# The depthwise convolution's products moved from GpSimd to VectorE in a hybrid decoder step on eight cores

## The chip, the cores and the metric

The kernel runs on the 8 cores of one Trainium2 chip, the same program on each. The metric is the device time in microseconds (us) of the slowest core.

## The reference, cut to what matters

```python
xn = rmsnorm(x, g1)                               # x: 512 prompt rows and 8 sample rows, 1024 wide, float32
q, k, v, glu, gates = split(xn @ w_in)            # 3 head groups x 8 heads x 64
q, k = rmsnorm(q), rmsnorm(k)                     # per head
a, b = split(glu); u = a * sigmoid(b)
A = softmax_combined(dilated_attention(q, k, v)) @ w_attn_out
c = depthwise_conv(u, width=31) + conv_b          # 31 taps back in time, for each channel
C = silu(layernorm(c over channels)) @ w_conv_out
h = x + (sigmoid(g_A) * A + sigmoid(g_C) * C) @ w_o
y = h + relu(rmsnorm(h) @ w_ff1) ** 2 @ w_ff2
# also returned: the new keys and values, the last inputs of the convolution,
# and the sample caches, most of whose rows are copied unchanged
```

## The kernel before, in words

Each core owns 64 prompt rows and one sample row (ROWS = 65) and goes through all the weights. They come from memory as 76 chunks of 1 MB (128 partitions x 2048 float32) in the order of the list ORDER, whose index is the chunk's number here. Chunks 0 to 5, 7 and 9 are GLU (eight tiles of 128 channels). Q chunks are 6, 8, 10, 12, 14 and 16. The twelve KV chunks are 11, 13, 15, 17, 19 and 21 to 27. Gates are 18, 20 and 28 to 33. The attention's projection (ATTN) is 34 and 35, the convolution's (CONV) 36 to 39, w_o (MERGE) 40 to 43, the channel mixer 44 to 75.

A GLU chunk is multiplied as float32. Every other chunk is split: ScalarE copies it to `w_high` (`split_high`, L732), VectorE subtracts to get `w_low` (`split_low`, L936), and TensorE runs three products, x_high and x_low on w_high (L539 and L540, or L571 and L572), then x_high on w_low (L544 or L576). A chunk needs a buffer `w_raw`, one of 3 `w_high` and one of 2 `w_low`.

Every engine runs one list in order. For each chunk number e (both engines first wait until TensorE has finished chunk e):

- ScalarE: `jobs(e)`, then `split_high(e + 3)`, which waits for chunk e + 3 to land, then `later(e)`. For a KV chunk `jobs` makes the squares of k (L790) and copies v (L798), and `later` makes the inverse root (L736, L738). TensorE uses the squares in the middle of chunk e + 1 (`k_mean`, L610).
- VectorE: `jobs(e)`, then `split_low(e + 2)`, then `later(e)`: for a KV chunk `k_feat` (L1097), which reads the accumulator of chunk e and frees it; after chunk 16 the normed queries (L1091); after chunk 19 the first scores are scaled (L1110) once ScalarE has made their exponentials (L898); at the end of `later` stands one tile sum of the convolution (L1137) where e is in CONV_SUM_AT.
- TensorE: chunk e with short jobs amid it and behind it. Behind chunk 17 it transposes the queries (L585), behind chunk 19 it makes the first scores (L693). There are four accumulator banks for the chunks; the first half of chunk 23 (KV 7) reuses the bank that `k_feat` of chunk 21 (KV 5) frees.
- SyncE: `load(c)` sends chunk c, once its buffer is free: for a buffer that held a split chunk, when `w_low` of that chunk is made. With four buffers chunk c waits for chunk c - 4. From chunk 21 on there is a fifth buffer, `w_raw_products`, which lies over the convolution's products, so that its first load waits for all eight tile sums (`conv_sum`, KT = 8). From chunk 31 on there is a sixth. Behind each of the loads 4 to 32 SyncE sends one of 29 cache copies (memory to memory, 256 KB most of them, L479).
- GpSimd: for each of the 8 tiles the convolution's products (L1192): u in windows of 16 and of 15 taps times the taps, 64 rows x 31, into two buffers by turns. VectorE then sums each tile over the taps.

The layer norm's mean and variance are made by TensorE (L623): 8 products of the ones matrix with a channel tile each, 96 columns wide, behind chunks 23 and 25.

The two lines of tables that matter most:

```python
COPY_AT = 4                                   # copies behind the loads 4 to 32
CONV_SUM_AT = [4, 5, 7, 8, 9, 11, 12, 13]     # VectorE's tile sums, by chunk number
```

Of the kernel before, what the change touches and what calls it, by code (L numbers as in the profile page):

```python
# [83 lines left out]
ORDER += [(ATTN, 0, 0), (ATTN, 1, 0), (CONV, 0, 0), (CONV, 0, 1), (CONV, 1, 0), (CONV, 1, 1)]  # L84
# [41 lines left out]
CONV_MEAN_AT, CONV_VAR_AT, CONV_ACT_AT = KV_AT[7], KV_AT[9], KV_END + 4  # L126
# [65 lines left out]
def build_step(nc, weights, xt, x_own, consts, norm1_gain, params, q_gain, cache_k, cache_v, state, y, k_out, v_out, u_out,  # L192
               k_copy, v_copy, state_copy):
    ctx = ExitStack()
    with ctx:
# [161 lines left out]
        c_tiles = c_all[:, 0:KT * ROWS].rearrange("p (k c) -> p k c", k=KT)  # L357
        c_sq_tiles = c_sq[:, 0:KT * ROWS].rearrange("p (k c) -> p k c", k=KT)
# [1009 lines left out]
```

## Time and profile before

| what | us |
|---|---|
| median of 3 runs (346.16 to 359.97) | 347.28 |
| the profiled execution | 340.82 |
| its span, first to last instruction, slowest core | 339.0 |
| spans of the eight cores | 334.8 to 339.0 |
| TensorE busy in the span | 309.1 |
| VectorE busy | 249.1 |
| ScalarE busy | 202.4 |
| GpSimd busy | 71.3 |

The rows show one profiled execution on its slowest core. Its time is 1.8 us more than its span (what lies around it) and 6.5 us under the median of the runs. Times count from the span's start.

### The profile page before, as it was taken

Reading aid. Unit: us, or ns where it says so; the run is one execution under the profiler, and the core shown is the slowest. Engines: PE = TensorE matmul, PEld = TensorE weight load, DVE = VectorE, ACT = ScalarE, POOL = GpSimd, SP = SyncE. Lnnn points to the kernel's source line nnn. Section 1 sums busy time; section 2 is a strip of 40 time slices with the busy share of each in tenths; the row PEclk is TensorE's granted clock in tenths of the full one; section 3 lists DMA queues with packets and bytes.
Section 4 is the critical chain, followed back from the end, with each engine's and each line's share of the span. In section 5 each row is a group of like instructions: output and inputs, shape, how many; then the busy total and the mean of one; then the engine's idle time right before and its main releaser. Section 6 shows DMA issues by size and latency. Waiting matters only on the chain.

```text
span 339.0 us, 4757 instructions; the slowest of 8 cores (334.8 to 339.0 us)
## 1 busy us (share of the span) xinstructions
PE 309.1 (91%) x1839; PEld 234.2 (69%) x1839; DVE 249.1 (73%) x217; ACT 202.4 (60%) x237; POOL 71.3 (21%) x49
## 2 busy tenths in 40 slices
PE   0897869987669999999999999999999999999996
PEld 0787757876658889999998767556556655555543
DVE  1575798897798966428157666999788898787775
ACT  3233433633666646645546767787679977776761
POOL 2003177999592500200220200000000000000000
PEclk9999997999799999999999999999999999999999
DMA  5999998999977999999497467799999999999951
GB/s 128 321 331 311 300 262 300 222 268 271 291 271 234 264 235 287 275 197 329 144 258 262 147 221 276 259 300 328 354 323 329 339 338 360 337 342 347 342 198 33
DMA packets 16481, 92.67 MB, mean 273 GB/s; under 512 B 2278, under 2 KB 4647, under 8 KB 6474
## 3 DMA queue, kind: packets, MB, share of 16 engines
q1 hardware_dynamic: 14844, 89.47, 83.9%
q10 hardware_dynamic: 1102, 1.76, 2.5%
q0 software_dynamic: 512, 1.13, 1.0%
q8 instruction: 15, 0.25, 0.4%
q14 instruction: 8, 0.07, 0.1%
HBM read 91.22 MB, written 8.06 MB: 293 GB/s over the span
## 4 chain that ended last, share of the span: by engine, by line
PE 60%; DMA 17%; DVE 12%; issue 4%; ACT 3%; SPq 3%; ACTq 1%; DVEq 0%
DMA w_raw<-weights 13%; PE ps L576 10%; PE ps L571 9%; PE ps L572 9%; DVE w_low L936 8%; PE ps L544 6%; PE ps L539 5%; PE ps L540 5%; PE ps L524 4%; DMA xn<-xt 4%; PE ps L631 2%; PE ps L693 2%; DVE xn L955 1%; PE ps L610 1%; ACT w_high L732 1%
## 5 line engine op out<-in xcount | busy, mean ns | idle before, releaser
L936 DVE TENSOR_TENSOR w_low<-w_raw,w_high 128x2048 fp32r<-128x2048 f32 x50 | 125.2, 2508 | 8.5 <-ACT w_high L732 5.8
L732 ACT ACTIVATE w_high<-w_raw 128x2048 fp32r<-128x2048 f32 x50 | 95.5, 1912 | 29.3 <-DMA w_raw<-weights 23.4
L1192 POOL TENSOR_TENSOR prod<-u,par 128x1024 f32<-128x1024 f32 (+1 forms) x16 | 47.7, 3016 | 39.9 <-DVE u L961 28.4
L539 PE MATMUL ps<-x_high,w_high 128*128 128x258 f32 x192 | 49.6, 294 | 2.9 <-ACT q_sq L754 2.9
L540 PE MATMUL ps<-x_low,w_high 128*128 128x258 f32 x192 | 48.3, 288 | 0.0
L539 PEld LDWEIGHTS ps<-x_high,w_high 128*128 128x128 f32 x192 | 37.0, 193 | 3.7 <-ACT q_sq L754 3.2
L540 PEld LDWEIGHTS ps<-x_low,w_high 128*128 128x128 f32 x192 | 37.2, 194 | 0.3
L524 PE MATMUL ps<-xn,w_raw 128*128 128x158 f32 x224 | 32.8, 304 | 2.3 <-ACT glu_sig L768 1.2
L524 PEld LDWEIGHTS ps<-xn,w_raw 128*128 128x128 f32 x224 | 31.1, 191 | 3.7 <-issue 3.0
L544 PE MATMUL ps<-x_high,w_low 128*128 128x258 f32 x192 | 27.6, 287 | 3.7 <-DVE w_low L936 3.7
L544 PEld LDWEIGHTS ps<-x_high,w_low 128*128 128x128 f32 x192 | 25.3, 193 | 4.1 <-DVE w_low L936 4.1
L571 PE MATMUL ps<-w_high,h_high 128*65 128x512 f32 x64 | 25.5, 398 | 0.5 <-DVE h_low L940 0.5
L571 PE MATMUL ps<-w_high,hid_high 128*65 128x512 f32 x64 | 25.2, 394 | 0.1
L572 PE MATMUL ps<-w_high,h_low 128*65 128x512 f32 x64 | 25.2, 393 | 0.0
L572 PE MATMUL ps<-w_high,hid_low 128*65 128x512 f32 x64 | 25.2, 393 | 0.0
L936 DVE TENSOR_TENSOR w_low<-w_raw_products,w_high 128x2048 fp32r<-128x2048 f32 x10 | 22.9, 2288 | 1.8 <-ACT w_high L732 1.4
L571 PE MATMUL ps<-w_high,x_high 128*65 128x512 f32 x56 | 22.9, 410 | 0.0
L572 PE MATMUL ps<-w_high,x_low 128*65 128x512 f32 x56 | 22.0, 394 | 0.0
L732 ACT ACTIVATE w_high<-w_raw_products 128x2048 fp32r<-128x2048 f32 x10 | 19.1, 1913 | 3.1 <-DMA w_raw_products<-weights 1.7
L790 ACT ACTIVATE sq<-ps 128x258 f32<-128x258 f32 x12 | 4.6, 385 | 25.9 <-PE ps L544 25.9
L936 DVE TENSOR_TENSOR w_low<-w_raw_x_low,w_high 128x2048 fp32r<-128x2048 f32 x8 | 18.3, 2282 | 2.0 <-PE ps L576 2.0
L736 ACT ACTIVATE rstd<-ps,stat 128x258 f32<-128x258 f32 x14 | 6.6, 474 | 20.0 <-PE ps L610 13.1
(172 smaller groups left out, 489.2 us busy)
## 6 DMA issues: line engine op xcount, KB each, us to landing
w_raw<-weights SPq DMA_DIRECT2D x57, 1024.0 KB, 10.5
w_raw_products<-weights SPq DMA_DIRECT2D x10, 1024.0 KB, 11.4
w_raw_x_low<-weights SPq DMA_DIRECT2D x8, 1024.0 KB, 9.0
xn<-xt SPq DMA_DIRECT2D x4, 516.0 KB, 9.6
k_copy<-cache_k SPq DMA_DIRECT2D x8, 256.0 KB, 13.0
v_copy<-cache_v SPq DMA_DIRECT2D x8, 256.0 KB, 16.8
k_copy<-cache_k SPq DMA_DIRECT2D x4, 255.5 KB, 9.8
v_copy<-cache_v SPq DMA_DIRECT2D x4, 255.5 KB, 14.4
```

The costliest lines, as they stand in the source:

```text
L524: mm = pe.matmul(acc(GLU, n, tile)[:, 0:GLU_N], w[:, k, tile, :], x, start=k == 0, stop=k == KT - 1)
L539: pe.matmul(out, w_high[:, k, tile, :], x_high[:, x_set, k, :], start=k == 0, stop=False)
L540: pe.matmul(out, w_high[:, k, tile, :], x_low[:, x_set, k, :], start=False, stop=False)
L544: mm = pe.matmul(out, w_low[:, k, tile, :], x_high[:, x_set, k, :], start=False, stop=k == KT - 1)
L571: pe.matmul(out, rows_high[:, k0 + k, :], w_high[:, k, :], start=first and k == 0, stop=False)
L572: pe.matmul(out, rows_low[:, k0 + k, :], w_high[:, k, :], start=False, stop=False)
L576: mm = pe.matmul(out, rows_high[:, k0 + k, :], w_low[:, k, :], start=False, stop=last and k == 3)
L631: mm = pe.matmul(out[:, 0:P], v_tok[:, i % 2, n // 2, n % 2, :], probs_t[:, n * P:(n + 1) * P], start=n == 0, stop=n == 2 * G - 1)
L693: mm = pe.matmul(scores_ps[:, g * KEYS:(g + 1) * KEYS], q_blk[:, g, p, :], k_feat[:, p % 2, g, 0:KEYS], start=True, stop=True)
L732: act.activation(high[s % HIGH][:, :], raw[b][:, :], ACT.Copy).then_inc(high_done, 1)
L936: dve.tensor_tensor(low[s % LOW][:, :], raw[RAW_BUFFER[c][0]][:, :], high[s % HIGH][:, :].bitcast(F32), ALU.subtract).then_inc(low_done, 1)
L1192: pool.tensor_tensor(prods[n % 2][:, :, t0:t0 + taps], windows(u[:, n, u0:u0 + OWN], taps), by_tap, ALU.mult).then_inc(prod_done, 1)
```

## The change

VectorE makes the products itself, in one buffer: a product of 16 taps, one of 15, and the sum behind them, at the end of `later(e)` for e in the new CONV_SUM_AT. GpSimd loses its loop. VectorE also adds the eight channel tiles for the layer norm (`c_sum`), so that mean and variance are one product of 65 columns each. The fifth buffer comes at chunk 23. The cache copies go behind loads 4 to 12, one each, and 15 to 24, two each. The projections are reordered: chunks 34 to 39 are CONV 0 and 0, CONV 1, ATTN 0, CONV 1, ATTN 1. The sigmoid of the convolution comes one chunk sooner.

```diff
-ORDER += [(ATTN, 0, 0), (ATTN, 1, 0), (CONV, 0, 0), (CONV, 0, 1), (CONV, 1, 0), (CONV, 1, 1)]
+ORDER += [(CONV, 0, 0), (CONV, 0, 1), (CONV, 1, 0), (ATTN, 0, 0), (CONV, 1, 1), (ATTN, 1, 0)]
...
-CONV_MEAN_AT, CONV_VAR_AT, CONV_ACT_AT = KV_AT[7], KV_AT[9], KV_END + 4
+CONV_MEAN_AT, CONV_VAR_AT, CONV_ACT_AT = KV_AT[7], KV_AT[9], KV_END + 3
...
-COPY_AT = 4
-CONV_SUM_AT = [4, 5, 7, 8, 9, 11, 12, 13]
+COPIES_BEHIND = {c: 1 for c in range(4, 13)}
+COPIES_BEHIND.update({c: 2 for c in range(15, 25)})
+CONV_SUM_AT = [6, 8, 10, 12, 13, 15, 17, 19]
...
-RAW_MORE = (21, 31)
+RAW_MORE = (23, 31)
...
-                if COPY_AT <= c < COPY_AT + len(copies):
-                    dst, src = copies[c - COPY_AT]
+                for _ in range(COPIES_BEHIND.get(c, 0)):
+                    dst, src = copies[sent]
                     sp.dma_start(dst, src).then_inc(copied, 16)
+                    sent += 1
...
-                    src, ready = (c_all, c_bias) if kind == "c_mean" else (c_sq, c_sq_done)
-                    pe.wait_ge(ready, 1)
-                    for k in range(KT):
-                        mm = pe.matmul(out[:, 0:LN_N], ones, src[:, k * ROWS:k * ROWS + LN_N], start=k == 0, stop=k == KT - 1)
-                    close_aux(job, mm)
+                    pe.wait_ge(c_sum_done, 1 if kind == "c_mean" else 2)
+                    close_aux(job, pe.matmul(out[:, 0:ROWS], ones, c_sum[:, 0 if kind == "c_mean" else 1, :], start=True, stop=True))
...
                 if e in CONV_SUM_AT:
                     t = CONV_SUM_AT.index(e)
+                    dve.wait_ge(u_done, t + 1)
+                    if t:
+                        dve.wait_ge(conv_sum, t)
+                    for t0, taps, u0 in ((0, EVEN_TAPS, ODD_N), (EVEN_TAPS, ODD_TAPS, 0)):
+                        by_tap = chan[:, t, t0:t0 + taps].unsqueeze(1).broadcast_to([P, OWN, taps])
+                        dve.tensor_tensor(prod[:, :, t0:t0 + taps], windows(u[:, t, u0:u0 + OWN], taps), by_tap,
+                                          ALU.mult).then_inc(prod_done, 1)
                     dve.wait_ge(prod_done, 2 * (t + 1))
-                    dve.tensor_reduce(c_tiles[:, t, 0:OWN], prods[t % 2][:, :, :], AX.X, ALU.add).then_inc(conv_sum, 1)
+                    dve.tensor_reduce(c_tiles[:, t, 0:OWN], prod[:, :, :], AX.X, ALU.add).then_inc(conv_sum, 1)
...
+                    dve.tensor_reduce(c_sum[:, 0, :], c_tiles.rearrange("p k c -> p c k"), AX.X, ALU.add).then_inc(c_sum_done, 1)
+                if e == CONV_MEAN_AT + 1:
+                    dve.wait_ge(c_sq_done, 1)
+                    dve.tensor_reduce(c_sum[:, 1, :], c_sq_tiles.rearrange("p k c -> p c k"), AX.X, ALU.add).then_inc(c_sum_done, 1)
```

VectorE's rows from `k_feat` of chunk 15 to the first normed queries, before. `k_feat`, `kv_new` and `c_all` are tiles of the keys, the sample's keys and values, and the convolution's sums; the numbers behind names are buffers.

```order
L1097 SCALAR_TENSOR_TENSOR k_feat<-ps,par,rstd 128x258
L1103 COPY kv_new<-k_feat 128x3
L1104 COPY kv_new<-v_feat 128x3
L994 TENSOR_REDUCE stat<-q_sq 65x8
L936 TENSOR_TENSOR w_low_56<-w_raw_51,w_high_54 128x2048
```

And with the change:

```order
L1095 SCALAR_TENSOR_TENSOR k_feat<-ps,par,rstd 128x258
L1101 COPY kv_new<-k_feat 128x3
L1102 COPY kv_new<-v_feat 128x3
L1141 TENSOR_TENSOR prod<-u,par 128x64x16
L1141 TENSOR_TENSOR prod<-u,par 128x64x15
L1144 TENSOR_REDUCE c_all<-prod 128x64
L989 TENSOR_REDUCE stat<-q_sq 65x8
L931 TENSOR_TENSOR w_low_56<-w_raw_51,w_high_54 128x2048
```

The sixth tile of the convolution now stands between `k_feat` of chunk 15 and the sum of the queries' squares; before, all eight sums were done by chunk 13.

VectorE's rows at chunk 19, from the first scores on, before:

```order
L936 TENSOR_TENSOR w_low_57<-w_raw_products,w_high_54 128x2048
L1097 SCALAR_TENSOR_TENSOR k_feat<-ps,par,rstd 128x258
L1108 RECIPROCAL stat<-stat 128x1
L1110 TENSOR_SCALAR score<-score,stat 128x768
L936 TENSOR_TENSOR w_low_56<-w_raw_50,w_high_55 128x2048
```

And with the change:

```order
L931 TENSOR_TENSOR w_low_57<-w_raw_50,w_high_54 128x2048
L1095 SCALAR_TENSOR_TENSOR k_feat<-ps,par,rstd 128x258
L1106 RECIPROCAL stat<-stat 128x1
L1108 TENSOR_SCALAR score<-score,stat 128x768
L1141 TENSOR_TENSOR prod<-u,par 128x64x16
L1141 TENSOR_TENSOR prod<-u,par 128x64x15
L1144 TENSOR_REDUCE c_all<-prod 128x64
L931 TENSOR_TENSOR w_low_56<-w_raw_51,w_high_55 128x2048
```

The eighth tile, on whose sum the fifth buffer's first load waits, is the last thing that VectorE does for chunk 19.

SyncE's rows from load 21 to load 24, before (`w_raw_50` to `w_raw_52` and `w_raw_49` are the four buffers; the copies are the caches'):

```order
L450 DMA w_raw_products<-weights 128x2048
L479 DMA k_copy<-cache_k 16x4096
L450 DMA w_raw_50<-weights 128x2048
L479 DMA k_copy<-cache_k 16x4096
L450 DMA w_raw_51<-weights 128x2048
L479 DMA k_copy<-cache_k 16x4096
L450 DMA w_raw_52<-weights 128x2048
```

And with the change:

```order
L448 DMA w_raw_50<-weights 128x2048
L478 DMA v_copy<-cache_v 16x4096 x2
L448 DMA w_raw_51<-weights 128x2048
L478 DMA v_copy<-cache_v 16x4096 x2
L448 DMA w_raw_products<-weights 128x2048
L478 DMA v_copy<-cache_v 16x4096 x2
L448 DMA w_raw_52<-weights 128x2048
```

The load that waits for the eight sums is now number 23, with loads 24 and later queued behind it on SyncE.

## Rows read from the trace of the kernel before

**Rows 1.** Page, part 2: the span in 40 slices of 8.5 us, busy tenths.

```profile
PE   0897869987669999999999999999999999999996
DMA  5999998999977999999497467799999999999951
```

**Rows 2.** Stretches: busy us of each engine, granted clock, DMA share, GB/s.

```profile
core 0: us, PE busy (x) PEld busy (x) DVE busy (x) ACT busy (x) POOL busy (x), PEclk, DMA share, GB/s
30.00:57.00 27.00, 22.19 (x136) 19.03 (x137) 24.67 (x20) 9.70 (x12) 14.77 (x6) 0.94 0.98 292
57.00:63.00 6.00, 6.00 (x36) 4.37 (x35) 3.25 (x3) 3.52 (x6) 6.00 (x3) 1.00 0.73 199
63.00:99.00 36.00, 29.27 (x186) 24.91 (x184) 31.54 (x16) 19.46 (x23) 31.85 (x12) 0.95 0.99 288
99.00:108.00 9.00, 7.25 (x48) 6.16 (x49) 8.62 (x5) 3.19 (x6) 3.52 (x2) 1.00 0.56 178
108.00:150.00 42.00, 42.00 (x325) 39.09 (x323) 27.75 (x40) 24.68 (x39) 7.21 (x10) 1.00 0.99 257
168.00:215.00 47.00, 46.61 (x329) 37.22 (x328) 29.46 (x36) 31.60 (x43) 4.45 (x7) 1.00 0.69 224
215.00:320.00 105.00, 104.02 (x483) 61.37 (x482) 89.46 (x59) 82.80 (x71) 0.00 (x0) 1.00 1.00 336
```

**Rows 3.** VectorE's timeline: start us, us, line, operation, tiles.

```profile
16.78 3.27 DVE L955 SCALAR_TENSOR_TENSOR xn<-xn,gain,rstd 128x258 f32<-128x258 f32 x8 [1.82 <-ACT rstd L738]
...
30.69 7.15 DVE L955 SCALAR_TENSOR_TENSOR xn<-xn,gain,rstd 128x258 f32<-128x258 f32 x8
...
42.73 4.04 DVE L940 TENSOR_TENSOR x_low<-xn,x_high 128x2064 fp32r<-128x2064 f32 x1 [0.36 <-ACT x_high L773]
...
94.30 6.39 DVE L936 TENSOR_TENSOR w_low<-w_raw,w_high 128x2048 fp32r<-128x2048 f32 x1
...
101.01 2.20 DVE L1137 TENSOR_REDUCE c_all<-prod 128x64 f32<-128x1984 f32 x1
103.14 4.48 DVE L936 TENSOR_TENSOR w_low<-w_raw,w_high 128x2048 fp32r<-128x2048 f32 x2
...
130.11 0.62 DVE L1110 TENSOR_SCALAR score<-score,stat 128x768 f32<-128x768 f32 x1
...
140.89 0.70 DVE L1143 TENSOR_TENSOR c_all<-c_all,par 128x520 f32<-128x520 f32 x1
```

**Rows 4.** Page, part 5: groups; busy us, mean ns of one | idle before.

```profile
L936 DVE TENSOR_TENSOR w_low<-w_raw,w_high 128x2048 fp32r<-128x2048 f32 x50 | 125.2, 2508 | 8.5 <-ACT w_high L732 5.8
...
L936 DVE TENSOR_TENSOR w_low<-w_raw_products,w_high 128x2048 fp32r<-128x2048 f32 x10 | 22.9, 2288 | 1.8 <-ACT w_high L732 1.4
```

**Rows 5.** TensorE's timeline: first matmuls of chunks 16 and 18, then around chunk 23.

```profile
104.70 0.39 PE L571 MATMUL ps<-w_high,x_high 128*65 128x512 f32 x1
...
114.41 0.42 PE L571 MATMUL ps<-w_high,x_high 128*65 128x512 f32 x1
...
138.02 0.60 PE L610 MATMUL ps<-sq,cst 128*128 128x258 f32 x2
...
141.55 1.50 PE L631 MATMUL ps<-probs_t,v_tok 128*128 128x128 f32 x12
...
149.34 1.92 PE L623 MATMUL ps<-c_all,cst 128*128 128x96 f32 x16
151.10 1.49 PE L693 MATMUL ps<-k_feat,q_blk 128*128 128x256 f32 x6
```

**Rows 6.** ScalarE's timeline: w_high of chunk 22, squares of chunk 21.

```profile
125.10 1.92 ACT L732 ACTIVATE w_high<-w_raw 128x2048 fp32r<-128x2048 f32 x1 [0.24 <-DMA w_raw<-weights]
...
134.68 0.39 ACT L790 ACTIVATE sq<-ps 128x258 f32<-128x258 f32 x1 [2.51 <-PE ps L544]
```

**Rows 7.** SyncE's queue: the load of chunk 23.

```profile
112.54 0.33 SPq L450 DMA_DIRECT2D w_raw<-weights  x1
```

**Rows 8.** The weight loads (L450): from issue to landing.

```profile
DMA to landing us min/median/max: 4.7/10.5/20.3
```

More of the change, by code:

```diff
@@ L139 @@
 GATE_AT = S_SCORES_AT + 1
-MERGED_T_AT = (AT[CONV, 1, 0], AT[MERGE, 0, 0])
+MERGED_T_AT = (AT[CONV, 1, 1], AT[MERGE, 0, 0])
 BEHIND[MERGED_T_AT[0]] += [("merged_t", 0)]
@@ L271, in build_step @@
         PROD0 = at
-        prod_0, at = place("prod_0", [P, OWN, CW], F32, at)
+        prod, at = place("prod", [P, OWN, CW], F32, at)
         at = PROD0 + 2 * 4 * D
         s_prod, at = place("s_prod", [P, KT, CW], F32, at)
-        LN_N = 96
-        c_all, at = place("c_all", [P, KT * ROWS + LN_N - ROWS], F32, at)
+        c_all, at = place("c_all", [P, KT * ROWS], F32, at)
         glu_sig, at = place("glu_sig", [P, 2, GLU_N], F32, at)
@@ L355, in head_columns @@
             return bass.AP(a.tensor, a.offset, [a.ap[0], [step, PAIRS]])
[L357 to L358 removed]
+        c_tiles = c_all[:, :].rearrange("p (k c) -> p k c", k=KT)
+        c_sq_tiles = c_sq[:, :].rearrange("p (k c) -> p k c", k=KT)
         raw_full = [sem(f"raw_full{i}") for i in range(len(raw))]
@@ L468, in _ @@
             sp.dma_start(by_tile(raw[0])[:, :, 1, :], first[:, :, 1, :]).then_inc(raw_full[0], 16)
+            sent = 0
             for c in range(1, CHUNKS):
@@ L475, in _ @@
                     sp.dma_start(par[:, :], params).then_inc(par_in, 16)
-                if COPY_AT <= c < COPY_AT + len(copies):
-                    dst, src = copies[c - COPY_AT]
+                for _ in range(COPIES_BEHIND.get(c, 0)):
+                    dst, src = copies[sent]
                     sp.dma_start(dst, src).then_inc(copied, 16)
+                    sent += 1
+            assert sent == len(copies)
             for n in range(2):
@@ L1026, in jobs @@
                     dve.tensor_reduce(one(S_MIN, HEADS), aux(("s_scores", 0))[0:HEADS, 0:S_ALL + G], AX.X, ALU.min).then_inc(s_min, 1)
+                if kind == CONV and half == 1:
+                    gate_conv(n)
                 if kind == ATTN:
@@ L1030, in jobs @@
                     dve.tensor_tensor(a_tok[:, cols], acc(ATTN, n)[0:ROWS, :], gates[n][:, 0, :], ALU.mult).then_inc(a_gated, 1)
-                if kind == CONV and half == 1:
-                    gate_conv(n)
-                    merge(n)
+                    if n == 0:
+                        merge(0)
+                if e == AT[ATTN, 1, 0]:
+                    merge(1)
                 for i in range(2):
@@ L1167, in _ @@
             pool.memset(s_q[:, :, :, :], 0.0).then_inc(zero_done, 1)
-            pool.memset(c_all[:, KT * ROWS:], 0.0).then_inc(zero_done, 1)
             def query_gain(g):
@@ L1176, in _ @@
             pool.wait_ge(par_in, 16)
-            for n in range(KT):
-                pool.wait_ge(u_done, n + 1)
-                if n == 1:
-                    pool.wait_ge(x_low_done, 1)
-                if n >= 2:
-                    pool.wait_ge(conv_sum, n - 1)
-                if n == KT - 1:
-                    pool.wait_ge(gain_in, 16)
-                    pool.tensor_scalar(gain_q[:, :], gain_q[:, :], -1.0 / E ** 0.5, None, ALU.mult).then_inc(gain_done, 1)
-                    query_gain(0)
-                for t0, taps, u0 in ((0, EVEN_TAPS, ODD_N), (EVEN_TAPS, ODD_TAPS, 0)):
-                    by_tap = chan[:, n, t0:t0 + taps].unsqueeze(1).broadcast_to([P, OWN, taps])
-                    pool.tensor_tensor(prods[n % 2][:, :, t0:t0 + taps], windows(u[:, n, u0:u0 + OWN], taps), by_tap,
-                                       ALU.mult).then_inc(prod_done, 1)
+            pool.wait_ge(gain_in, 16)
+            pool.tensor_scalar(gain_q[:, :], gain_q[:, :], -1.0 / E ** 0.5, None, ALU.mult).then_inc(gain_done, 1)
+            query_gain(0)
             pool.wait_ge(u_new, 1)
```

17 lines of the change are left out of this document (8 added, 9 removed).

## The prediction, made before the change was run

> **What bounds the kernel now.** First the slices of the page [rows 1], TensorE against DMA. TensorE has gaps only in the first third; DMA has its gaps later. The table of stretches puts numbers on it [rows 2]. From 30 to 108 us TensorE idles 27 - 22.19 in the first stretch, 36 - 29.27 in the third, 9 - 7.25 in the fourth: 13.3 us. DMA is at 0.98 and 0.99 there, except from 57 to 63 (0.73) and 99 to 108 (0.56). From 108 to 215 TensorE has no gap to speak of, while DMA idles in part (0.69 from 168 to 215) since the buffers are full. From 215 on both are full. So a microsecond that TensorE gains before 108, or work taken off it after, passes through to the end, and one that it loses does too: the loads behind are released by buffers that TensorE's progress frees. The 13.3 us are the most that an earlier start of the KV stage can bring.
>
> Then VectorE's timeline [rows 3], for what holds TensorE early on. The same eight `xn` operations take 3.27 us without GpSimd's products beside them and 7.15 with them; `x_low` takes 4.04; one `w_low` takes 6.39 where two take 4.48 once GpSimd has stopped. The tile sum of the same time takes 2.20 as everywhere.
>
> **The change part by part.** Work costs come from rows, the times at which things happen from following the four lists of the engines one after another.
>
> *GpSimd's products go.* Over the 50 `w_low` of ordinary buffers the mean is 2508 ns, over ten late ones 2288 [rows 4]: 50 x 0.22 = 11.0 us of slowing. With `xn` (3.9) and `x_low` (4.04 against about 2.3: 1.7) VectorE gets 16.6 us back, all before 112.
>
> *VectorE makes the products.* An element costs (2.29 - 0.70) / (2048 - 520) = 1.04 ns by the `w_low` and the 520-element operation [rows 3, 4], so 1.15 us for 1024 elements and 1.08 for 960: 2.2 a tile, 17.8 for eight. With its 2.20 sum and the wait between, a tile is a block of 4.45 us at the end of `later`. In total VectorE breaks even. In place it doesn't: the early stage is freed and chunks 6 to 19 get the blocks.
>
> *The lead up to chunk 16.* `x_high` and `x_low` come 3.9 us sooner, the `w_low` of chunk 6 no longer waits, and chunks 8 to 13 are sent sooner. DMA was full, so arrivals gain the idle share from 57 to 63 (0.27 x 6 = 1.6 us) and the two copies that no longer stand behind loads 13 and 14. What does a copy cost? A load and a copy are 1.31 MB: 5.1 us at the 257 GB/s of 108 to 150, 4.55 at the 288 of 63 to 99; a load alone takes 1.05 MB / 336 = 3.1 [rows 2]. So a copy costs 1.4 to 2.0; I take 1.7. The walk gives chunk 11 done about 3 us sooner, chunk 13 about 9 (it no longer waits for ScalarE to free the accumulator late), and chunk 16 begins near 94 instead of 104.70 [rows 5]: a lead of 10 to 11.
>
> The Trainium skill (SBUF — State Buffer, "A bandwidth-pool intuition that's wrong") gives some 358 GB/s between HBM and one core; the 336 here agree roughly. By that figure a copy, read and written, is 0.52 MB / 358 = 1.5 us, an estimate, and my sum below would come out 1 to 2 us smaller.
>
> *What eats the lead.* Copies: by the landing of chunk 22 the new list has 23 copies ahead of it (9 and 14), the old one 18. Five more are 5 x 1.7 = 8.5 us; the idle shares that can be filled are 1.6 and 0.44 x 9 = 4.0. So chunk 22 lands about 2.9 us later than before, 128.0 instead of 125.1 [rows 6], though everything else wants it sooner. Chunk 18 lands near 98.6. ScalarE stands in `split_high(18)` till then and its copy ends at 100.5; only then come the inverse root (0.9) and VectorE's `k_feat` of chunk 15, at 101.9. Behind that now stands a block of 4.45 (106.6 with `kv_new`), then the queries' sum 0.6, `w_low` 2.3 and the normed queries, on which TensorE waits behind chunk 17. Chunk 18 begins near 111.3 instead of 114.41: lead 3. Chunk 17's block comes before the last query copies (121.9), so the first scores start there instead of 124.0: lead 2.
>
> *Chunk 23.* Its load left at 112.54 [rows 7] and now waits for the eighth tile. ScalarE waits for chunk 22 (128.0), copies it (129.9), makes the root (130.8) and the exponentials (132.3); VectorE scales the scores by 133.1, where it was done at 130.7 [rows 3], and needs its block: 137.6. From issue to landing is 4.7 at best and 10.5 in the median [rows 8]; the queue has run empty, so I take 5.5: 143. ScalarE, in order, stands in `split_high(23)` till 144.9, so the squares of chunk 21, at 134.68 before [rows 6], come at 145, and TensorE's `k_mean` amid chunk 22 near 145.3 instead of 138.02 [rows 5]. Then the two copies behind load 23 (3.4) and load 24 (3.1): 149.5, `w_high` 151.4, root 152.3, `k_feat` of chunk 21 152.8, which frees the bank for chunk 23. Chunk 23 began at 143.0 and now begins 9.8 later. Queued behind the held load are loads 24 to 26; waiting for VectorE's block are `w_low` of chunk 22 and all of ScalarE's later steps.
>
> *Mean and variance.* Sixteen matmul records from 149.34 to 151.10 [rows 5] become two of the same kind, 0.22 us: 1.5 off TensorE, twice. VectorE gets two sums of 520 elements, 0.7 to 1.0 each; they lie in its idle time (27.75 busy of 42, [rows 2]). They cost nothing while TensorE doesn't wait for `w_low`.
>
> With the first of the two, chunk 24 begins near 160.9 instead of 152.6: 8.3 late.
>
> *Order of the projections.* From 168 to 215 TensorE idles 0.4 us, waiting for the attention's low part at its first projection; CONV first hides this. The two gatings on VectorE have a chunk each as cover. 0.4 at most.
>
> **The sum.** +8.3 at chunk 24, less 1.5 (variance) and 0.4: +6.4 on the profiled 340.8, which is 347.2. The runs' median is 1.019 times that execution, so 353.8 on its scale. Bounds of the copy: at 1.4 chunk 22 lands at 126.5 and the end comes 2 us sooner (+4.3), at 2.0 2 us later (+8.5). The landing of chunk 23 at 4.7 or 7 after its issue: -0.8 or +1.5. So +3 to +10, 350 to 358.
>
> **The rivals.** A measurement of this kernel can tell about 2% from no change, 7 us.
>
> *The lead is kept.* If the copies fit into DMA time that I count as full, and chunk 23 lands before ScalarE asks for it, TensorE keeps much of the 10 us, and the 3.4 us come on top: -6 to -13, middle 338. For it: DMA idles elsewhere, and chunk 22's `w_high` waited only 0.24 us for its landing, with some 9 us until TensorE used it. Against: 257 GB/s at a share of 0.99.
>
> *A wash.* ScalarE isn't held by chunk 22, the exponentials end before VectorE has its second `w_low` done, and the block ends at 133 instead of 137.6. Chunk 23 lands at 138.5, chunk 24 near 145, chunk 24 begins about 3 late, and the 1.9 us pay for most of it: +1, 348. The Trainium skill (Perfetto Trace Analysis, on work that either engine can do) advises taking work off a saturated VectorE and warns that GpSimd shares a port with it; the 31.54 of 36 us busy with 16.6 us of slowing [rows 2, 4] show both sides of that here.
>
> *Starved for longer (the slower side).* The same mechanism, deeper: if the load of chunk 23 leaves after 142, ScalarE is held at 23, 24 and 25 in turn, each of the last two with two copies ahead of it (6.5 us a chunk against the 5.8 to 6.3 that TensorE takes for a KV chunk), and no step catches up. Chunk 24 begins 14 late: +12, 359. It decides from 4 us of further delay on, which copies at 2.0 and a few waits of VectorE would make.
>
> That the additions and the sooner products do nothing at all is excluded by the rows of the slowed `w_low`.
>
> **How the numbers follow.** Forecast 0.40, lead kept 0.20, wash 0.20, starved 0.20. Faster by over 2% is most of the second: 0.16. Slower by over 2% (above 354.2) is the starved case and almost half of the forecast: 0.38. The rest, 0.46, lies within. The range of 339 to 361 takes in the wash and the forecast whole and two thirds of each outer case; the forecast's own range is 350 to 358. Predicted: 353.8.
>
> **What would show it.** Right: `w_low` at 2.3 us throughout, with the `xn` group at 3.3; chunk 16 begins near 94; copies drag the landing of chunks 18 to 22 to where ScalarE waits for them; SyncE's load of chunk 23 leaves near 137, DMA idle ahead of it; TensorE has a gap of 7 us or more in all around chunks 22 and 23; then no gap until 215, as before; L623's successor takes two matmul records. Wrong: chunk 18 beginning before 107, the load of chunk 23 leaving before 130, no gap at chunk 22, or products that take much more than 1.15 us each.

## The result, and the profile after

The changed kernel takes 356.47 us (median of 4 runs, 355.38 to 357.5) against 346.72 for the kernel before on the same chip: ratio 1.035, 95% interval 1.031 to 1.039. It is slower. The profiled execution took 355.38, its slowest core (core 0) 353.6 from first to last instruction; the cores lie between 345.0 and 353.6. Some executions of each kernel are several per cent slower, with a lower granted clock on the cores of one half of the chip, and the ratios in this text leave them out, so they are not always the quotient of two medians. The forecast was +1.9%; it is +3.5%. Between the two profiled executions (340.82 and 355.38) the difference is +14.6 us, where the sum of terms gave +6.4. Both are slowest cores; the mean span of the eight cores rises by 11.2 (337.5 to 348.7).

In what follows a number of the changed kernel is of its core 0, the slowest, if no core is named. The cores differ by some us in when a chunk comes, so where a comparison hangs on it, the mean of the eight is given too.

The slices of the page, 8.8 us each, after (before: [rows 1]):

```profile
PE   0989859967896699469999999999999999999995
PEclk9999989999997799859999999999999999999999
DMA  6999997999999990599938447499999999999961
```

TensorE has four new dips, at slices 13 and 14 (106 to 124 us) and 17 and 18 (141 to 159), and its granted clock dips at both. DMA has a hole at slice 16 (133 to 141), with half a share at the next, that was not there before. The stretches, to be laid beside [rows 2]:

```profile
core 0: us, PE busy (x) PEld busy (x) DVE busy (x) ACT busy (x) POOL busy (x), PEclk, DMA share, GB/s
30.00:57.00 27.00, 22.31 (x141) 19.69 (x142) 15.34 (x20) 9.42 (x10) 0.71 (x1) 0.94 1.00 300
57.00:63.00 6.00, 6.00 (x36) 4.39 (x35) 3.52 (x4) 4.05 (x6) 1.04 (x1) 1.00 0.60 182
63.00:99.00 36.00, 29.66 (x202) 25.29 (x201) 31.00 (x24) 17.24 (x20) 2.23 (x3) 1.00 1.00 263
99.00:108.00 9.00, 8.18 (x52) 6.29 (x51) 6.84 (x4) 3.77 (x4) 0.00 (x0) 1.00 1.00 240
108.00:150.00 42.00, 31.76 (x200) 27.68 (x200) 34.15 (x39) 15.53 (x25) 4.75 (x6) 0.85 0.69 172
150.00:168.00 18.00, 14.67 (x98) 14.02 (x99) 8.44 (x11) 10.33 (x17) 1.71 (x4) 0.79 0.96 263
168.00:215.00 47.00, 47.00 (x361) 41.55 (x360) 28.44 (x39) 28.34 (x45) 5.59 (x10) 1.00 0.62 217
```

VectorE is relieved where it was to be: 15.34 us of 27 in the first stretch, 24.67 before. TensorE gained nearly nothing by it there (22.31 against 22.19). DMA moved 27 x 300 + 6 x 182 + 36 x 263 + 9 x 240 = 20.8 MB between 30 and 108; the same sum over [rows 2] is 21.0 MB. The faster VectorE got the loads no sooner. From 108 to 150 TensorE is 10.2 us short of the whole stretch that it had before, and its granted clock is 0.85 instead of 1.00.

TensorE's timeline, the places to be compared with [rows 5] (in brackets the idle time before the row, and what ended it):

```profile
100.27 0.39 PE L572 MATMUL ps<-w_high,x_high 128*65 128x512 f32 x1
...
110.71 0.58 PE L540 MATMUL ps<-x_high,w_high 128*128 128x258 f32 x1 [2.96 <-ACT q_sq L752]
...
119.28 0.43 PE L586 MATMUL ps<-cst,q_tok 65*128 65x65 f32 x4 [3.05 <-DVE q_tok L1089]
...
120.14 0.67 PE L572 MATMUL ps<-w_high,x_high 128*65 128x512 f32 x1
121.03 0.63 PE L572 MATMUL ps<-w_high,x_high 128*65 128x512 f32 x1
...
131.23 1.47 PE L691 MATMUL ps<-k_feat,q_blk 128*128 128x256 f32 x6
...
153.09 1.20 PE L611 MATMUL ps<-sq,cst 128*128 128x258 f32 x2 [6.59 <-ACT sq L788]
...
167.12 0.33 PE L622 MATMUL ps<-c_sum,cst 128*128 128x65 f32 x2
```

Chunk 16 begins at 100.27, 4.4 sooner than before; chunk 18 at 120.14, 5.7 later; the first scores (L691) at 131.23, 7.2 later; `k_mean` of chunk 21 (L611) at 153.09, 15.1 later. Chunk 24 begins at 168.45, 16.2 later than the 152.24 before; of these 1.6 come back by the end. On the mean of the eight cores chunk 16 begins 6.2 sooner (98.1 against 104.2) and chunk 18 3.4 later (117.3 against 113.9).

VectorE's timeline at chunk 16 and at chunk 19, then SyncE's loads 23 and 24, then ScalarE's `w_high` of chunk 23 and the squares of chunk 21 behind it (before: [rows 6, 7]):

```profile
109.45 0.49 DVE L1095 SCALAR_TENSOR_TENSOR k_feat<-ps,par,rstd 128x258 f32<-128x258 f32 x1 [3.58 <-ACT rstd L736]
...
110.12 3.37 DVE L1141 TENSOR_TENSOR prod<-u,par 128x1024 f32<-128x1024 f32 x2
113.52 2.22 DVE L1144 TENSOR_REDUCE c_all<-prod 128x64 f32<-128x1984 f32 x1
115.66 0.68 DVE L989 TENSOR_REDUCE stat<-q_sq 65x8 f32<-65x512 f32 x1
116.25 2.28 DVE L931 TENSOR_TENSOR w_low<-w_raw,w_high 128x2048 fp32r<-128x2048 f32 x1
118.45 1.89 DVE L1089 TENSOR_TENSOR q_tok<-q_tok,stat 65x512 f32<-65x512 f32 x3
...
138.49 2.29 DVE L1141 TENSOR_TENSOR prod<-u,par 128x1024 f32<-128x1024 f32 x2
140.81 2.22 DVE L1144 TENSOR_REDUCE c_all<-prod 128x64 f32<-128x1984 f32 x1
```

```profile
143.05 0.33 SPq L448 DMA_DIRECT2D w_raw_products<-weights  x1
145.66 0.79 SPq L448 DMA_DIRECT2D w_raw<-weights  x1
```

```profile
150.76 1.91 ACT L730 ACTIVATE w_high<-w_raw_products 128x2048 fp32r<-128x2048 f32 x1 [12.56 <-DMA w_raw_products<-weights]
152.57 0.37 ACT L788 ACTIVATE sq<-ps 128x258 f32<-128x258 f32 x1
```

The chain reads off line by line: the eighth tile ends at 143.0, load 23 leaves at 143.05 (112.54 before), ScalarE has stood 12.56 us waiting for it, and the squares that TensorE's `k_mean` needs come behind that copy, at 152.57. The table of 4 us stretches shows DMA's hole ahead of the load and the clock around the gaps:

```profile
112.00:116.00 4.00, 4.00 (x20) 3.94 (x19) 3.96 (x3) 1.92 (x1) 3.06 (x6) 0.50 1.05 279
...
120.00:124.00 4.00, 4.00 (x14) 2.44 (x14) 3.88 (x10) 1.56 (x1) 0.00 (x0) 0.57 0.90 228
124.00:128.00 4.00, 4.00 (x33) 3.62 (x32) 3.43 (x5) 1.41 (x4) 0.00 (x0) 1.00 0.93 200
...
136.00:140.00 4.00, 4.00 (x35) 4.00 (x34) 3.27 (x6) 2.17 (x6) 0.00 (x0) 1.00 0.00 0
...
152.00:156.00 4.00, 2.91 (x11) 2.65 (x12) 2.29 (x1) 1.92 (x4) 0.00 (x0) 0.50 0.98 274
```

### The profile page after: what moved, and what is told of

Read it like the earlier page. It is cut to its first block, busy times and chain, and to the rows that moved or that the text cites. A ratio compares the mean times of both kernels' runs of the same rounds, so it can differ in the third digit from the quotient of the medians.

```text
span 353.6 us, 4703 instructions; the slowest of 8 cores (345.0 to 353.6 us)
## 1 busy us (share of the span) xinstructions
PE 311.6 (88%) x1811; PEld 234.9 (66%) x1811; DVE 254.1 (72%) x235; ACT 201.9 (57%) x237; POOL 18.3 (5%) x32
## 4 chain that ended last, share of the span: by engine, by line
PE 45%; DMA 32%; DVE 9%; ACT 5%; issue 5%; SPq 3%; ACTq 0%; DVEq 0%
DMA w_raw<-weights 25%; PE ps L577 9%; PE ps L572 9%; PE ps L573 9%; DVE w_low L931 4%; DMA xn<-xt 4%; DMA cache_rows<-cache_k 4%; PE ps L540 3%; PE ps L541 3%; PE ps L545 3%; PE ps L525 3%; PE ps L629 2%; DVE prod L1141 2%; ACT w_high L730 2%; PE ps L691 1%
## 5 line engine op out<-in xcount | busy, mean ns | idle before, releaser
L730 ACT ACTIVATE w_high<-w_raw 128x2048 fp32r<-128x2048 f32 x51 | 97.6, 1913 | 53.7 <-DMA w_raw<-weights 46.1
L931 DVE TENSOR_TENSOR w_low<-w_raw,w_high 128x2048 fp32r<-128x2048 f32 x51 | 116.7, 2291 | 15.5 <-PE ps L577 8.9
L540 PE MATMUL ps<-x_high,w_high 128*128 128x258 f32 x192 | 51.6, 302 | 4.0 <-ACT q_sq L752 4.0
L931 DVE TENSOR_TENSOR w_low<-w_raw_products,w_high 128x2048 fp32r<-128x2048 f32 x9 | 20.6, 2287 | 9.5 <-issue 7.5
L572 PE MATMUL ps<-w_high,h_high 128*65 128x512 f32 x64 | 25.4, 398 | 0.5 <-DVE h_low L935 0.5
L730 ACT ACTIVATE w_high<-w_raw_products 128x2048 fp32r<-128x2048 f32 x9 | 17.2, 1907 | 14.6 <-DMA w_raw_products<-weights 13.7
L572 PE MATMUL ps<-w_high,hid_high 128*65 128x512 f32 x64 | 25.2, 394 | 0.0
L572 PE MATMUL ps<-w_high,x_high 128*65 128x512 f32 x56 | 24.8, 443 | 0.0
L573 PE MATMUL ps<-w_high,x_low 128*65 128x512 f32 x56 | 23.8, 426 | 0.0
L1095 DVE SCALAR_TENSOR_TENSOR k_feat<-ps,par,rstd 128x258 f32<-128x258 f32 x12 | 5.8, 486 | 19.0 <-ACT rstd L736 18.9
L1141 DVE TENSOR_TENSOR prod<-u,par 128x1024 f32<-128x1024 f32 (+1 forms) x16 | 19.4, 1251 | 0.0
L577 PE MATMUL ps<-w_low,hid_high 128*65 128x512 f32 x64 | 17.5, 396 | 0.9 <-DVE w_low L931 0.9
```

The lines of the kernel that those rows point to most:

```text
L540: pe.matmul(out, w_high[:, k, tile, :], x_high[:, x_set, k, :], start=k == 0, stop=False)
L572: pe.matmul(out, rows_high[:, k0 + k, :], w_high[:, k, :], start=first and k == 0, stop=False)
L573: pe.matmul(out, rows_low[:, k0 + k, :], w_high[:, k, :], start=False, stop=False)
L577: mm = pe.matmul(out, rows_high[:, k0 + k, :], w_low[:, k, :], start=False, stop=last and k == 3)
L730: act.activation(high[s % HIGH][:, :], raw[b][:, :], ACT.Copy).then_inc(high_done, 1)
L931: dve.tensor_tensor(low[s % LOW][:, :], raw[RAW_BUFFER[c][0]][:, :], high[s % HIGH][:, :].bitcast(F32), ALU.subtract).then_inc(low_done, 1)
```

## The experiments

The theory after the result: three pieces of timetable cost the time, not the work that was moved. They are the fifth buffer, whose load waits for the eighth tile; the pairs of copies, and those among the first loads; and the late tiles, which stand ahead of the normed queries. The rivals: the products cost VectorE more than they give back, or something that isn't in the list of changes (small cache rows that land late) sets the first third. Each kernel is the changed one with one edit, unless it says "the kernel before with". The ratio is always to the kernel before; the changed kernel itself has 1.035. Each ratio is known to about half a per cent either way, so a difference of two ratios to somewhat more. The expectations call these theories H (the held load), C (the pairs of copies), V (VectorE overloaded by the products) and L (the late cache rows).

### The fifth buffer at chunk 25

```diff
-RAW_MORE = (23, 31)
+RAW_MORE = (25, 31)
```

> The changed kernel with the fifth buffer from chunk 25 on instead of 23, so that load 23 waits only for w_low of chunk 19, and load 25 for the eighth tile. Theory H (the held load costs most): load 23 leaves near 134 instead of 143 us, ScalarE's 12.6 us wait for it falls to under 4, and the time falls by 6 to 9 us, to about 348. Rival C (the pairs of copies cost most, the held load only shows where DMA is late anyway): ScalarE then waits for chunks 23 and 24 one after another, and the time falls by 3 us at most.

Measured: 1.011 (1.006 to 1.016), so 2.4% less, some 8 us. SyncE's queue on core 0:

```profile
130.40 0.33 SPq L448 DMA_DIRECT2D w_raw<-weights  x1
142.31 0.33 SPq L448 DMA_DIRECT2D w_raw_products<-weights  x1
```

Load 23 leaves at 130.40 instead of 143.05. The first load to `w_raw_products`, now number 25, still leaves at 142.31 and holds nobody: its `w_high` starts at 149.88 without a wait. The gap of 6.59 us at chunk 22 is gone (two of 1.49 and 1.31 are left, at 137.51 and 144.54); the one at the queries is not (3.91 at 115.77). So the held load costs the change some 2%. That is the most that any of the three pieces gives back by itself, though the early tiles below are within its interval.

### One copy behind each of the loads 4 to 32

```diff
-COPIES_BEHIND = {c: 1 for c in range(4, 13)}
-COPIES_BEHIND.update({c: 2 for c in range(15, 25)})
+COPIES_BEHIND = {c: 1 for c in range(4, 33)}
```

> The changed kernel with the copies as before, one behind each of the loads 4 to 32. Theory C: chunks 16 to 22 land 2 to 8 us sooner, the first scores start near 125 instead of 131, and the time falls by 8 us or more. Theory H: load 23 still leaves only after the eighth tile, near 139, its landing is the same 7 us later, and the time falls by 3 to 5 us. If copies behind loads 13 and 14 matter, chunk 13 is done later than at 89.7.

Measured: 1.025 (1.019 to 1.030), 1.0% less. Load 23 still leaves late, at 140.49 on core 6, the slowest (133.7 to 141.3 on the eight), and ScalarE waits 11.68 us for it there:

```profile
147.31 1.91 ACT L729 ACTIVATE w_high<-w_raw_products 128x2048 fp32r<-128x2048 f32 x1 [11.68 <-DMA w_raw_products<-weights]
```

The pairs cost something by themselves, but less than the held load.

### The changed copies on the kernel before

```diff
-                if COPY_AT <= c < COPY_AT + len(copies):
-                    dst, src = copies[c - COPY_AT]
+                for _ in range(COPIES_BEHIND.get(c, 0)):
+                    dst, src = copies[sent]
```

> The kernel before with the changed copies (one behind loads 4 to 12, two behind 15 to 24) and nothing else. Theory C: chunks 18 to 24 land up to 8 us later than before and the time rises by 5 us or more, to 352. Theory H: the load of chunk 23 isn't held, the buffers' lead of some 9 us at chunk 22 takes the copies up, and the time stays within 2 us of before.

Measured: 1.019 (1.014 to 1.025), the cost that theory C expected. On core 2, the slowest, ScalarE now waits 4.62 us for chunk 22, where [rows 6] show 0.24, and TensorE has gaps of 1.75 at 120.10 (an inverse root of ScalarE) and of 3.70 at 137.69 (ScalarE's gate), which the kernel before doesn't have:

```profile
137.69 0.58 PE L542 MATMUL ps<-x_high,w_high 128*128 128x258 f32 x1 [3.70 <-ACT gate L757]
```

Without any product on VectorE the new places of the copies alone cost 1.9%. In the changed kernel taking them back gives only 1.0%. The rest may lie in the shadow of the held load; no run shows that by itself.

### Buffer at 25 and single copies together

The edits of the two kernels above, both in the changed kernel.

> The changed kernel with both the fifth buffer at chunk 25 and one copy behind each of the loads 4 to 32; the tiles stay at 6 to 19. If held load (2.4%) and pairs (1.0%) add, it comes out level with the kernel before, at 1.00. If they are the same loss seen twice, it stays near 1.01 as with the fifth buffer alone. What remains in either case is the wait for the normed queries behind chunk 17, 3 to 5 us.

Measured: 1.004 (0.999 to 1.009). The two savings, 2.4 and 1.0, add up to 3.1 of 3.4. What is left behind 100 us, on every core, is the gap at the queries, 4.6 to 5.2 us, with the tiles in their late places.

### The tiles at their early places

```diff
-CONV_SUM_AT = [6, 8, 10, 12, 13, 15, 17, 19]
+CONV_SUM_AT = [4, 5, 6, 7, 8, 10, 11, 13]
```

> The changed kernel with its eight tiles at chunks 4, 5, 6, 7, 8, 10, 11 and 13 (VectorE idles 8.6 us there, and all are done before the copies come in pairs). Theory H: load 23 leaves once a buffer is free, before 125, ScalarE has no long wait, and the time falls by 8 us or more. Theory V (VectorE is simply overloaded by 18 us of products): the tiles delay w_low of chunks 8 to 14 instead, and the time falls by under 3 us. Theory C: falls by 2 to 5 us, since chunks 16 to 22 still land late.

Measured: 1.015 (1.007 to 1.023), 2.0% less. This removes two waits at a time: no tile stands ahead of the normed queries, and the fifth buffer's load isn't held, because the eighth tile is done by chunk 13. TensorE's gaps of 1 us and more from 66 to 168, on core 0:

```profile
68.28 1.34 PE L577 MATMUL ps<-w_low,x_high 128*65 128x512 f32 x4 [3.11 <-DVE w_low L931]
...
75.16 1.52 PE L545 MATMUL ps<-x_high,w_low 128*128 128x258 f32 x8 [2.31 <-DVE w_low L931]
...
93.50 1.14 PE L577 MATMUL ps<-w_low,x_high 128*65 128x512 f32 x4 [1.00 <-DVE w_low L931]
...
111.02 0.43 PE L586 MATMUL ps<-cst,q_tok 65*128 65x65 f32 x4 [1.37 <-DVE q_tok L1089]
...
133.95 0.58 PE L540 MATMUL ps<-x_high,w_high 128*128 128x258 f32 x1 [3.22 <-ACT gate L752]
```

The gap at the queries is 1.37 instead of 3.05, the one of 6.59 at chunk 22 is gone. The first two are the price of early tiles, waits for `w_low` behind a tile. The last, on ScalarE's gate, is the one that the pairs made on the kernel before (3.70 at 137.69).

### The cache rows two chunks later

```diff
-CACHE_T_AT = [5, 6, 7, 8]
+CACHE_T_AT = [7, 8, 9, 10]
```

TensorE's largest gap in the first third is 4.66 us, at 47.83, on small rows of the cache (1.07 before). SyncE sends no load between 44.18 and 57.88, since load 11 waits for TensorE to finish chunk 7, and DMA's share from 57 to 63 is 0.60. This kernel transposes the rows later.

> The changed kernel with the four transposes of the cached keys behind chunks 7 to 10 instead of 5 to 8, so that TensorE doesn't stand 4.7 us at chunk 6 for their rows. Theory L (that wait lost the lead: it delays the end of chunk 7 and so the load of chunk 11, and DMA idles at 57 to 63 us): chunk 6 starts near 43, load 11 leaves near 53, chunks 11 to 18 land 4 to 5 us sooner, and the time falls by 4 us or more. Rival: DMA's own queue sets the landings, load 11 leaves sooner and lands as before, and the time falls by less than 2 us.

Measured: 1.033 (1.027 to 1.040), no difference. ScalarE's copies of chunks 10 and 11 on core 1, the slowest:

```profile
64.46 1.91 ACT L730 ACTIVATE w_high<-w_raw 128x2048 fp32r<-128x2048 f32 x1 [8.46 <-DMA w_raw<-weights]
69.00 1.91 ACT L730 ACTIVATE w_high<-w_raw 128x2048 fp32r<-128x2048 f32 x1 [1.33 <-DMA w_raw<-weights]
```

The gap on the cache rows is gone, and with it DMA's idle time: load 11 leaves at 51.61 on core 1 and 50.45 on core 0, against 57.23 and 57.88 in the changed kernel, and the share from 57 to 63 is 0.98 and 1.01. Yet on core 1 chunk 10's copy starts at 64.46 instead of 59.60, after 8.46 us of waiting for its landing. On other cores the landings do come sooner for a while (chunk 13's copy starts at 74.6 on the mean of the eight, 77.3 in the changed kernel), but by chunk 16 nothing is left of it: it begins at 98.3 on the mean, against 98.1. Sending sooner did not make the later landings sooner. What takes the early gain away again was not found.

### No copies behind the first loads

```diff
-COPIES_BEHIND = {c: 1 for c in range(4, 13)}
-COPIES_BEHIND.update({c: 2 for c in range(15, 25)})
+COPIES_BEHIND = {c: 2 for c in range(15, 25)}
+COPIES_BEHIND.update({c: 1 for c in range(25, 34)})
```

> The changed kernel with no copies behind the loads 4 to 12: 2 each behind 15 to 24 as before, and the nine others one each behind 25 to 33. It asks what kept chunk 16 from its early start (forecast 94, was 100.3 us) and so where the miss of 8 us before chunk 18 comes from. If the copies among the first loads set the landings (my theory now), nine copies of 1.4 to 2.0 us less ahead of chunk 13 bring the landings of chunks 12 to 16 some 8 to 14 us forward, bounded by VectorE: chunk 16 starts near 93, chunk 18 near 110, and the end comes 5 to 9 us sooner than the changed kernel (ratio 1.01 to 1.02), DMA with gaps before 100. Rival: VectorE and the buffers set the pace before chunk 16 (blocks of 4.5 us for tiles): then chunk 16 stays near 99 to 101, DMA idles more there, and the ratio stays at 1.03.

Measured: 1.006 (1.002 to 1.010). TensorE on core 4, the slowest, chunks 16 and 18, then `k_mean` of chunk 21:

```profile
93.95 0.39 PE L572 MATMUL ps<-w_high,x_high 128*65 128x512 f32 x1
...
109.61 0.67 PE L572 MATMUL ps<-w_high,x_high 128*65 128x512 f32 x1
...
142.46 1.20 PE L611 MATMUL ps<-sq,cst 128*128 128x258 f32 x2 [6.46 <-ACT sq L788]
```

Chunk 16 begins at 93.95, chunk 18 10.5 us sooner than in the changed kernel, and so do load 23 (132.52) and `k_mean`. The held load is as it was (12.46 us of ScalarE's waiting, a gap of 6.46); only everything comes sooner. On the mean of the eight cores chunk 16 begins at 92.0 instead of 98.1 and chunk 18 at 107.6 instead of 117.3. DMA has moved the same amount by 108, 27 x 263 + 6 x 270 + 36 x 282 + 9 x 253 = 21.1 MB from 30 on, but with more weights and fewer copies in it. So the rival, that VectorE or the buffers set the pace before chunk 16, falls. It comes out a little better than expected. By this run a copy of the first nine costs 10.5 / 9 = 1.2 us at chunk 18 on the slowest cores, 9.7 / 9 = 1.1 on the mean.

By the figure of some 358 GB/s in the Trainium skill (SBUF — State Buffer, "A bandwidth-pool intuition that's wrong") a copy was 1.5 us, an estimate. The 1.2 measured here lies nearer to that than to the 1.7 that I took.

### The additions alone

The kernel before with the two sums on VectorE (`c_sum`) and a product of 65 columns each for mean and variance.

> The kernel before with only the layer norm's additions on VectorE (mean and variance one product each). By the prediction's term TensorE gets 1.5 us back twice, and the time falls by 3 us, to 0.991 of before. Rival: the two sums of 1.1 us each on VectorE come ahead of a w_low that TensorE waits for and eat it, so no change.

Measured: 0.995 (0.991 to 0.9995), 0.5% or 1.6 us. TensorE on core 4, the slowest:

```profile
152.31 0.33 PE L621 MATMUL ps<-c_sum,cst 128*128 128x65 f32 x2
```

Two records take the place of sixteen, 0.33 instead of 1.92 us [rows 5]. Of the 3 us that twice 1.5 promise, the end shows about half; the interval reaches from nothing to 3.2.

### Early tiles, the buffer at 21, one copy behind each load

This puts copies and buffer back to their old places and the tiles close to theirs (4, 5, 6, 7, 8, 10, 11, 13 instead of 4, 5, 7, 8, 9, 11, 12, 13), and keeps the rest of the change: products and sums on VectorE, the new order of projections.

```diff
-COPIES_BEHIND = {c: 1 for c in range(4, 13)}
-COPIES_BEHIND.update({c: 2 for c in range(15, 25)})
-CONV_SUM_AT = [6, 8, 10, 12, 13, 15, 17, 19]
+COPIES_BEHIND = {c: 1 for c in range(4, 33)}
+CONV_SUM_AT = [4, 5, 6, 7, 8, 10, 11, 13]
...
-RAW_MORE = (23, 31)
+RAW_MORE = (21, 31)
```

> The changed kernel with the tiles at chunks 4, 5, 6, 7, 8, 10, 11 and 13, the fifth buffer at chunk 21 again and one copy behind each of the loads 4 to 32. Nothing of the held load or of the pairs is left, while GpSimd's slowing of VectorE is gone and the layer norm's sums are on VectorE. If H and C together are the whole loss, this beats the kernel before by 1 to 2% (3 us from TensorE's shorter sums, and some lead at chunk 16). If VectorE is simply overloaded (V), it stays 1% slower.

It ran twice. Its first four runs took 339.18, 340.63, 346.66 and 351.62; the first two, some 1% under the 343.66 of the kernel before, are the ones to compare and too few for an interval. So it was run again with more rounds:

> The same kernel as e6 (early tiles, fifth buffer back at 21, one copy behind each of the loads 4 to 32), with more rounds for an interval. If the whole loss lay in the three pieces of timetable, the ratio is 0.985 to 1.00: what is left of the change (GpSimd idle, sums on VectorE 0.5 per cent, order of the projections) is worth 0 to 1.5 per cent. Rival: VectorE's products themselves cost more than the slowing they take away: ratio above 1.00.

Measured: 336.97 us, 0.981 (0.976 to 0.986), slightly under the range expected. No gap of 1 us or more is left behind 76. The rival, that the products cost more than the slowing that they take away, falls for the kernel's time. VectorE's own time does not shrink: it was busy for 249.1 us before and is for 254.1 in the changed kernel, 2.2 of them the two sums. What counts is where the time lies: on the mean of the eight cores chunk 16 begins at 100.8 here, 3.4 us sooner than before, which is 1.0% of the 1.9; the additions are 0.5. The three single savings, 2.4, 1.0 and 2.0, add up to 5.4%, which is the distance from 1.035 to 0.981. The sum is partly luck, since early tiles and the buffer overlap, and the edits of the buffer aren't the same (25 there, 21 here).

### The same, with the copies later

```diff
-COPIES_BEHIND = {c: 1 for c in range(4, 33)}
+COPIES_BEHIND = {c: 1 for c in range(9, 26)}
+COPIES_BEHIND.update({c: 2 for c in range(26, 32)})
```

> As e10, but the copies start behind load 9 (one each to 25, two each behind 26 to 31), so that five fewer stand among the loads that TensorE waits for in the first third, and more where DMA had a share of 0.69. If copies early on set the landings, chunk 16 starts 5 to 8 us sooner than in e10 and the ratio is 0.98 or under, unless they are made up at 150 to 215, where the idle 14 us of DMA take some 8 copies: there the gain is kept. Rival: VectorE sets the pace early on, or the pairs late on hold ScalarE: ratio as e10 or above.

Measured: 335.78 us, 0.977 (0.972 to 0.982), the fastest kernel of the study, but not apart from the one above. Chunk 16 begins at 101.17 against 100.89 there (99.9 against 100.8 on the mean), where 5 to 8 us were expected, so the rival holds for the first third: with early tiles VectorE sets the pace, and fewer copies don't help it. TensorE's gaps of 1 us and more between 50 and 165:

```profile
57.29 1.14 PE L577 MATMUL ps<-w_low,x_high 128*65 128x512 f32 x4 [1.27 <-DVE w_low L931]
...
69.22 1.14 PE L577 MATMUL ps<-w_low,x_high 128*65 128x512 f32 x4 [4.03 <-DVE w_low L931]
...
76.11 1.24 PE L545 MATMUL ps<-x_high,w_low 128*128 128x258 f32 x8 [2.54 <-DVE w_low L931]
```

All three are waits for `w_low`, and none of 1 us or more follows up to 168. VectorE sets this pace, being busy for 35.86 of the 36 us from 63 to 99.

## Why the prediction was right, and by how much too small

**What held.** The time lies inside the range and the forecast's direction was right; the mechanism around chunk 23 came out as forecast, but later. That the number lies inside owes something to luck. The sum was +6.4 with bounds of +3 to +10, and the kernel lost 14.6 us between the two profiled executions, 11.2 on the mean of the cores and some 12 by the ratio, each above +10. The forecast was put on the scale of a median of 347.28 before; by the ratio that median is 356.47 / 1.035 = 344.4, and without these 2.9 us the range would have ended near 355. The slowing of VectorE was GpSimd's: the same eight `xn` take 3.27 us instead of 7.15, and 51 `w_low` average 2291 ns instead of 2508.

```profile
L931 DVE TENSOR_TENSOR w_low<-w_raw,w_high 128x2048 fp32r<-128x2048 f32 x51 | 116.7, 2291 | 15.5 <-PE ps L577 8.9
...
L1141 DVE TENSOR_TENSOR prod<-u,par 128x1024 f32<-128x1024 f32 (+1 forms) x16 | 19.4, 1251 | 0.0
```

The Trainium skill (SBUF — State Buffer, "Who interferes with whom") says that an instruction of VectorE with two inputs in SBUF contends with one of GpSimd that reads SBUF, while a sum with one input does not. The 6.39 us of one `w_low`, which has two, against 2.3 without the products [rows 3], and the 2.20 of a tile sum amid them agree with it. Before, on VectorE:

```profile
66.16 2.20 DVE L1137 TENSOR_REDUCE c_all<-prod 128x64 f32<-128x1984 f32 x1
```

A block of one tile took 4.5 us (138.49 to 143.03) against 4.45. A pair of products took 2.28 against 2.2, one of the eight 3.37 (at 110.12), so that the total is 19.4 us against 17.8. Most of the difference was in the prediction's own numbers: 1.04 ns an element leave 0.16 us for an operation (0.70 - 520 x 1.04 ns), and 1024 and 960 elements then cost 1.22 and 1.16 us, 19.0 for eight tiles. The two sums for the layer norm took 1.12 and 1.11 us, a little over the 0.7 to 1.0 given.

**The step that failed: the lead up to chunk 16.** I gave it 10 to 11 us and it was 4.4 (6.2 on the mean of the eight cores). The term for the arrivals was wrong. I let them gain 1.6 us from the idle DMA at 57 to 63 and 3.4 from two copies fewer. The share there stayed at 0.60, and ScalarE's copies of chunks 13, 15, 16, 17 and 18 begin at 78.44, 87.03, 93.78, 100.29 and 106.69, against 78.11, 88.66, 93.85, 97.20 and 105.44 before: 1.6 sooner at chunk 15 and nothing behind it. The forecast had chunk 18 landing near 98.6. Two copies fewer hold only up to chunk 15: behind 15 the pairs begin, so that load 16 has 11 copies ahead of it against 12, load 17 as many as before (13), and load 18 one more. And loads that were sent sooner queued longer, for DMA moved the same 21 MB from 30 to 108 either way. I had written "DMA was full" and still let the loads gain.

With the nine early copies taken away chunk 16 begins at 93.95, where the forecast had it near 94. VectorE is busy for 35.86 of the 36 us from 63 to 99 there, so this is about as soon as the engines' lists allow. It agrees with the walk through the four lists, but is no proof of it, since that list of copies is another. The idle share at 57 to 63 came from the wait for the cache rows, which held up load 11; with that wait gone the share is 1.01, and chunk 16 begins no sooner on the mean of the cores.

**What followed from it.** `split_high(18)` stood until 108.6 instead of 100.5, so `k_feat` of chunk 15 came at 109.45 instead of 101.9, with the block behind it as forecast, and TensorE waited 3.05 us for the normed queries. Chunk 18 begins 8.8 us later than forecast (120.14, 111.3), and the first scores 9.3.

**From there on the sum is nearly right.** The first scores are 9.3 us later than forecast, load 23 leaves 5.5 later, `k_mean` comes 7.8 later, chunk 24 7.9 (16.2 late against 8.3), the end 8.2 (+14.6 against +6.4). The whole miss is in place by chunk 18; the held load, the squares behind `split_high(23)` and the two copies ahead of load 24 came as forecast, within 4 us each and within 2 together. The largest of these is the landing of load 23: `w_high` starts 7.7 us after it leaves, where I took 5.5 in an empty queue. Over the eight cores this time is 4.8 to 8.3 us.

**A term that was missing: TensorE's clock.** Behind its gap at 110.71 the granted clock is 0.50, which is 1.2 GHz, from 112 to 116, and 0.57 from 120 to 124; behind the gap at 153.09 it is 0.50 from 152 to 156. Before, it was 1.00 from 99 to 150 [rows 2]. Matmuls of a half KV tile follow one another every 0.215 us there, 0.12 at 2.4 GHz, and the L572 rows of chunk 18 every 0.86 against 0.46. Busy at half speed are 1.3 us from 110.7 to 112, 4.0 from 112 to 116, 3.4 of the 4 from 120 to 124, 2.9 from 152 to 156 and 1.7 from 156 to 160. Half of that, some 6 to 7 us, is what the gaps cost beyond their own length; it is an estimate from these rows, and no run held the clock up to measure it. It is part of the 8.2, beside the landings that gained nothing; some 4.4 of it are spent by 124.

**The rivals.** "The lead is kept" is out: DMA was full. "A wash" is out: the block ended at 143, not at 133. "Starved for longer" was the nearest by its number: it is to hold if load 23 leaves after 142, it left at 143.05, and chunk 24 began 16.2 late (14 there). On the other seven cores load 23 left at 138.3 to 142.1. But what this rival said happens then did not: ScalarE waits 12.56, 2.94 and 2.20 us for chunks 23, 24 and 25, and the lateness doesn't grow behind 23. The point of decision was reached by a later start of the same chain, not by copies at 2.0 us. The additions and the order: forecast 3.4 us, measured 1.6 for the additions; the order was not tried by itself.

**Where the expected gain of the move went.** It is real: products on VectorE with copies and buffer in their old places and the tiles near theirs give 0.981, of which 0.5% is the additions; what the order of the projections adds to it is not known. The change as made pays it away with its timetable.

## What to carry to other kernels

Before crediting an engine's saving to the end, add up what the DMA queues carry until the point in question: if the bytes don't change and the queue is full, an earlier issue is no earlier landing. When work moves onto an engine that runs one list in order, look at what stands behind the new rows and at whichever load or buffer waits for the last of them: here one load held for 12 us cost 2.4%, and moving the same rows a few chunks forward removed both waits. Changes to a timetable (copies, buffers, places of work) deserve a run each, apart from the work that they came with.

## What the runs showed of the hardware

A gap of TensorE can cost more than its length, since the granted clock falls behind it. In the changed kernel's core 0 it is 0.50 to 0.57 (1.2 GHz for most of the stretch) in a stretch of 4 us behind each of the idle times of 2.96, 3.05, 4.66 and 6.59 us, and 1.00 throughout from 63 to 99, where TensorE idles 2.48 us at the most in one piece. Behind the 4.66 us:

```profile
48.00:52.00 4.00, 4.00 (x12) 2.16 (x11) 0.00 (x0) 2.35 (x2) 0.71 (x1) 0.57 1.00 265
52.00:56.00 4.00, 4.00 (x27) 3.40 (x26) 3.03 (x2) 0.44 (x1) 0.00 (x0) 1.00 1.00 290
```

The kernel before has it too, on its core 0: 0.59 from 88 to 92, behind 2.95 us of waiting for ScalarE, and 0.67 from 52 to 56, behind 1.79 us at 51.05 and 1.07 at 46.64. So the length of one idle time does not tell it: the 2.48 us at 80.77 in the changed kernel were followed by 1.00.

A DMA share of 1.00 hides quite different rates: 300 GB/s from 30 to 57, 263 from 63 to 99, 240 from 99 to 108, all at 1.00, with the copies among the loads; without copies from 215 to 320 it is 321 to 340, at 0.94 to 1.00. A memory-to-memory copy of 256 KB among the loads cost 1.1 to 1.2 us at TensorE, where a load of 1 MB at 336 GB/s takes about 3.1.

The sum over eight channel tiles with a stride (520 elements to 65) takes 1.12 us on VectorE; the contiguous operation on 520 elements takes 0.70 [rows 3].
